# The last feed-forward block multiplies the high part of a weight tile with the high and low parts of its input in one 512-column product, and VectorE adds the two halves

## The chip, the cores and the metric

The kernel runs on one core of one Trainium2 chip. The metric is device time in microseconds (us) of one execution of the whole program, as the median of several runs. The core has five instruction streams that matter here: TensorE (PE in the rows, with its weight loads apart as PEld), VectorE (DVE), ScalarE (ACT), GpSimd (POOL) and SyncE, which issues most of the DMAs (SP).

## The reference

Two layers of a diffusion backbone over 256 latent and 256 context tokens, with a width of 1024. Each layer is a half-step SwiGLU block, a token mixer, and a second half-step SwiGLU block. Context tokens are needed until the second layer's mixer has read them, so the last feed-forward block sees the 256 latent tokens alone. That block is what the change is about:

```
def mod_input(z, mm, slot):
    return z * (1.0 + mm[:, 3 * slot + 1]) + mm[:, 3 * slot]
...
def swiglu(h, w1, w2):
    gate, up = jnp.split(h @ w1, 2, axis=-1)
    return (jax.nn.silu(gate) * up) @ w2
...
def ffn_sublayer(z, mm, slot, w1, w2, g, b):
    y = MACARON_WEIGHT * swiglu(mod_input(z, mm, slot), w1, w2)
    return gated_post_norm(z, y, mm, slot, g, b)
```

The hidden width is 2816, which is 22 chunks of 128; everything is float32.

## The kernel before

**Split products.** Activations are kept transposed: 128 features on the partitions, tokens along the free axis. TensorE gets float32 operands in its rounded float32r type. To keep float32's accuracy each operand is split into a high part (the value rounded to float32r, made by a cast on ScalarE) and a low part (value minus high part, a subtraction on VectorE). A product is then three matmuls into one PSUM bank, weights stationary and tokens moving: high weights times high input, low weights times high input, high weights times low input (`split_product`, lines 2019 to 2021, which appear in the rows as L2019, L2020 and L2021). A bank holds 512 float32 columns for each partition. Blocks that carry all 512 tokens use matmuls of 512 columns; the last block uses 256 columns of its bank.

**Units.** Weights come from HBM in units: a w1 unit is 128x1024 (8 tiles of 128x128, the contraction over the width), a w2 unit is 128x768 or 128x640 (6 and 5 tiles; two units make one output chunk with a contraction over 11 hidden chunks). SyncE loads them into a ring of 7 raw buffers, ScalarE casts the high part (L802) into a ring of 6, VectorE subtracts the low part (L1230). Semaphores tie these together: `lo_ready` tells TensorE that unit n is split, `w_used` tells the others that TensorE is done with it. The order on every engine is written out by hand; each engine runs its stream strictly in that order.

**The feed-forward block** (`ffn(fi)` on each engine, fi = 3 for the last one) has two halves of 11 hidden chunks. For each hidden chunk j (`hidden_step`) TensorE makes two units of products, the gate chunk and the up chunk, in two of four banks that go round (`jbank`). ScalarE takes Silu of the gate bank into tmp_a (L898); VectorE multiplies it with the up bank into tmp_b (L1464) and so frees both banks (`hraw_ready`); ScalarE casts the high part of h (L904), VectorE subtracts the low part (L1467). Between these ScalarE casts and VectorE subtracts two weight units, each four to five units ahead of TensorE. In the first half of a block ScalarE also prepares the residual (L854). Then come 8 output chunks (`oc`) of 11 products each. VectorE adds each of them, times its gate column, to the residual hz (`sum_z`, L1312), and in the second half adds it to a running sum for the norm (L1323), while ScalarE squares it (L864). The first four units of the first half go through `first_four` (L2138), which follows the norm chunk by chunk. After the last output chunk comes the final norm and the output.

Of the kernel before, what the change touches and what calls it, by code (L numbers as in the profile page):

```python
# [7 lines left out]
ALU = mybir.AluOpType  # L8
# [90 lines left out]
SUB_OF_FFN = (0, 2, 3, 5)  # L99

# [115 lines left out]
def make_plan():  # L216
# [111 lines left out]
    "par_in", "first_cols", "first_used", "first_sums", "first_read", "first_turned", "zeroed", "first_hi", "first_lo", "filter_in", "taps_in", "window_in", "dft0_in",  # L328
# [7 lines left out]
    "silu_ready", "hraw_ready", "hhi_ready", "h_ready",  # L336
# [5 lines left out]
    "spectrum", "spectrum_read", "odd_kept", "tap_norm", "tap_norm_read",  # L342
# [13 lines left out]
def hybrid_trunk(nc, x_t, par_d, w1_d, w2_d, ada_d, ew_d, ev_d, eo_d, ow_d, ov_d, oo_d, gu_d,  # L356
# [4 lines left out]
    with ExitStack() as ctx:  # L361
# [31 lines left out]
        a_hi = put("a_hi", [P, KC, T], F32R)  # L393
        A_LO = top[0]
        a_lo = put("a_lo", [P, KC, T], F32R)
# [22 lines left out]
        h_hi = put("h_hi", [P, HH, T], F32R, at=X + 24 * K)  # L418
        h_lo = put("h_lo", [P, HH, T], F32R, at=X + 46 * K)
        tmp_a = put("tmp_a", [P, 2, T], at=X + 68 * K)  # L420
        tmp_b = put("tmp_b", [P, 2, T], at=X + 72 * K)
        sq = put("sq", [P, 2, T], at=X + 76 * K)
        sum1 = put("sum1", [P, T], at=X + 80 * K)
# [347 lines left out]
        def _(act):  # L771
# [4 lines left out]
            act.dma_start(fw3[:], fw3_d).then_inc(s["taps_in"], 16)  # L776
# [434 lines left out]
        def _(dve):  # L1211
# [87 lines left out]
            def sum_z(m, c, j, half=1, group=None):  # L1299
# [9 lines left out]
                ws = groups(m) if group is None else (group,)  # L1309
                for w in ws:  # L1310
# [143 lines left out]
            def ffn(fi):  # L1454
                _, _, _, nt, adas = FFNS[fi]

                def hidden_step(n, m, j, pieces):

                    split_to(n + AHEAD + 1)
                    for p in pieces[:1]:  # L1460
                        add_ada(a, p)
                    dve.wait_ge(s["silu_ready"], m + 1)
                    dve.wait_ge(s["w_used"], n + 2)
                    V.tensor_tensor(tmp_b[:, m % 2, 0:nt], tmp_a[:, m % 2, 0:nt], jbank(j0 + n - n0 + 1)[:, 0:nt],  # L1464
                                    ALU.mult).then_inc(s["hraw_ready"], 1)
# [164 lines left out]
            def filter_scale():  # L1630

                dve.wait_ge(s["tap_norm"], 1)
                V.tensor_scalar(stat[:, 0, 0:YC], fbank(11)[:, 0:YC], RMS_EPS, None, ALU.add)\
# [1180 lines left out]
```

## Time and profile before

| | |
|---|---|
| median of 3 runs | 1705.17 us (1705.17 to 1707.12) |
| the profiled execution | 1705.41 us |
| its span, first to last instruction | 1703.6 us |
| mean granted TensorE clock over the span | 0.994 of full |
| TensorE busy | 1669.2 us (98%) |
| VectorE busy | 1157.8 us (68%) |
| ScalarE busy | 697.4 us (41%) |
| the last block on TensorE, from its first unit behind `first_four` to its last output | 1511.4 to 1689.6 us |

How to read it: the profiled execution's 1705.41 us stands beside the median of 1705.17 us, and 1.8 us of it lie outside of the span. Busy times are of work, not of waits. TensorE's matmuls overlap (the next one starts before the record of the last one ends), so what one costs in a stream is the distance from start to start, and not its duration.

### The profile page before, as it was taken

The numbers are of one execution on the slowest core, as the hardware profiler recorded it, in microseconds if no ns is written. First come the engines' busy times: TensorE is split into PE (matmuls) and PEld (weight loads), VectorE is DVE, ScalarE is ACT, GpSimd is POOL, SyncE is SP. The second block draws the span as 40 slices with busy tenths as digits, with TensorE's granted clock in tenths as the row PEclk, the third lists the DMA queues.
The fourth block names the chain that finished last, engine by engine and source line by source line (L and its number), as shares of the span: only waits on it lengthen the run. The fifth ranks groups of instructions, "written<-read, shape, count | busy, mean of one in ns | idle before, by whom it ended". The sixth has DMA issues, their size and how long they took to land. (4 is left out here: it accounts for less than half of the span.)

```text
span 1703.6 us, 24401 instructions
## 1 busy us (share of the span) xinstructions
PE 1669.2 (98%) x9588; PEld 1428.1 (84%) x9588; DVE 1157.8 (68%) x1797; ACT 697.4 (41%) x1117; POOL 71.1 (4%) x59
## 2 busy tenths in 40 slices
PE   7999999999999999999999999999999999999997
PEld 4788888889887888888888898888888888889997
DVE  5477948978576877778533476878466687765556
ACT  4443232225645436422222246322322277564443
POOL 1000000001000020000000010000000110200001
PEclk9999999999999999999999999999999999989998
DMA  9665546632321231654322334554465341245653
GB/s 317 239 210 175 164 156 223 207 95 83 103 78 60 72 126 67 206 179 155 114 96 88 89 121 149 198 168 147 162 221 186 98 149 62 89 139 166 203 163 110
DMA packets 86856, 248.43 MB, mean 146 GB/s; under 512 B 8836, under 2 KB 24869, under 8 KB 86742
## 3 DMA queue, kind: packets, MB, share of 16 engines
q1 hardware_dynamic: 86360, 245.98, 44.0%
q8 instruction: 76, 1.25, 0.3%
q0 software_dynamic: 160, 0.46, 0.1%
q10 hardware_dynamic: 222, 0.43, 0.1%
q14 instruction: 38, 0.31, 0.1%
HBM read 245.79 MB, written 1.05 MB: 145 GB/s over the span
## 5 line engine op out<-in xcount | busy, mean ns | idle before, releaser
L2019 PE MATMUL bank<-a_hi,w_hi 128*128 128x512 f32 (+1 forms) x1528 | 555.9, 364 | 2.3 <-DVE a_lo L1534 1.4
L2021 PE MATMUL bank<-a_lo,w_hi 128*128 128x512 f32 (+1 forms) x1528 | 553.8, 362 | 0.0
L2020 PE MATMUL bank<-a_hi,w_lo 128*128 128x512 f32 (+1 forms) x1528 | 553.8, 362 | 0.0
L1230 DVE TENSOR_TENSOR w_lo<-raw,w_hi 128x1024 fp32r<-128x1024 f32 (+1 forms) x338 | 381.7, 1129 | 171.7 <-ACT w_hi L802 165.0
L802 ACT CAST w_hi<-raw 128x1024 fp32r<-128x1024 f32 (+1 forms) x338 | 320.5, 954 | 163.8 <-DMA raw<-in_dram 159.7
L2019 PEld LDWEIGHTS bank<-a_hi,w_hi 128*128 128x128 f32 x1528 | 288.4, 189 | 49.2 <-issue 1.4
L2021 PEld LDWEIGHTS bank<-a_lo,w_hi 128*128 128x128 f32 x1528 | 288.4, 189 | 44.8
L2020 PEld LDWEIGHTS bank<-a_hi,w_lo 128*128 128x128 f32 x1528 | 288.5, 189 | 44.1
L1248 DVE SCALAR_TENSOR_TENSOR acc<-ada,scol,acc 128x1024 f32<-128x1024 f32 x189 | 234.8, 1279 | 4.5 <-DMA ada<-in_dram 2.3
L2019 PE MATMUL bank<-h_hi,w_hi 128*128 128x512 f32 (+1 forms) x638 | 230.2, 361 | 0.0
L2021 PE MATMUL bank<-h_lo,w_hi 128*128 128x512 f32 (+1 forms) x638 | 229.6, 360 | 0.0
L2020 PE MATMUL bank<-h_hi,w_lo 128*128 128x512 f32 (+1 forms) x638 | 229.5, 360 | 0.0
L904 ACT CAST h_hi<-tmp_b 128x512 fp32r<-128x512 f32 (+1 forms) x88 | 49.9, 567 | 326.3 <-DVE tmp_b L1464 326.3
L2021 PEld LDWEIGHTS bank<-h_lo,w_hi 128*128 128x128 f32 x638 | 120.5, 189 | 18.2
L2019 PEld LDWEIGHTS bank<-h_hi,w_hi 128*128 128x128 f32 x638 | 120.5, 189 | 18.0
L2020 PEld LDWEIGHTS bank<-h_hi,w_lo 128*128 128x128 f32 x638 | 120.5, 189 | 17.9
L1312 DVE SCALAR_TENSOR_TENSOR hz<-bank,acol,hz 128x256 f32<-128x256 f32 x136 | 61.2, 479 | 108.6 <-PE bank L2021 108.6
L898 ACT ACTIVATE tmp_a<-bank 128x512 f32<-128x512 f32 (+1 forms) x88 | 47.7, 543 | 189.5 <-PE bank L2021 183.3
L742 POOL TENSOR_TENSOR sum<-sum,sq 128x256 f32<-128x256 f32 (+1 forms) x41 | 63.1, 1538 | 1358.2 <-ACT sq L864 1358.1
L1464 DVE TENSOR_TENSOR tmp_b<-tmp_a,bank 128x512 f32<-128x512 f32 (+1 forms) x88 | 54.5, 620 | 78.1 <-PE bank L2021 77.9
L1467 DVE TENSOR_TENSOR h_lo<-tmp_b,h_hi 128x512 fp32r<-128x512 f32 (+1 forms) x88 | 55.1, 626 | 55.7 <-ACT h_hi L904 55.7
L864 ACT ACTIVATE sq<-hz 128x256 f32<-128x256 f32 (+1 forms) x51 | 25.4, 498 | 130.4 <-DVE hz L1312 130.3
(315 smaller groups left out, 1795.9 us busy)
## 6 DMA issues: line engine op xcount, KB each, us to landing
raw<-in_dram SPq DMA_DIRECT2D x229, 512.0 KB, 3.6
ada<-in_dram SPq DMA_DIRECT2D x120, 512.0 KB, 3.9
raw<-in_dram SPq DMA_DIRECT2D x64, 384.0 KB, 3.1
raw<-in_dram SPq DMA_DIRECT2D x64, 320.0 KB, 2.9
first<-in_dram SPq DMA_DIRECT2D x32, 256.0 KB, 6.3
first<-in_dram SPq DMA_DIRECT2D x8, 512.0 KB, 11.4
hz<-in_dram SPq DMA_DIRECT2D x4, 512.0 KB, 7.6
out_dram<-hz SPq DMA_DIRECT2D x8, 128.0 KB, 1.7
```

The lines of the kernel that those rows point to most:

```text
L742: g.tensor_tensor(sum2[:, cols], sum2[:, cols], sq[:, c % 2, cols], ALU.add).then_inc(s["s2_added"], 1)
L802: A.copy(hi_of(n)[:, 0:cols], raw[:, n % RING, 0:cols]).then_inc(s["hi_ready"], 1)
L898: A.activation(tmp_a[:, m % 2, 0:nt], jbank(j0 + n - n0)[:, 0:nt], ACT.Silu)\
L904: A.copy(h_hi[:, j, 0:nt], tmp_b[:, m % 2, 0:nt]).then_inc(s["hhi_ready"], 1)
L1230: V.tensor_tensor(lo_of(n)[:, 0:cols], raw[:, n % RING, 0:cols], hi_of(n)[:, 0:cols].bitcast(F32), ALU.subtract).then_inc(s["lo_ready"], 1)
L1248: ins = V.scalar_tensor_tensor(acc[:, w, cols], ada[:, p % 2, :], scol[:, w, k:k + 1], acc[:, w, cols], ALU.mult, ALU.add)
L1312: ins = V.scalar_tensor_tensor(hz[:, c, cols], jbank(j)[:, cols], acol[:, m, w, 2, c:c + 1], hz[:, c, cols], ALU.mult, ALU.add)
L1464: V.tensor_tensor(tmp_b[:, m % 2, 0:nt], tmp_a[:, m % 2, 0:nt], jbank(j0 + n - n0 + 1)[:, 0:nt], ALU.mult).then_inc(s["hraw_ready"], 1)
L1467: V.tensor_tensor(h_lo[:, j, 0:nt], tmp_b[:, m % 2, 0:nt], h_hi[:, j, 0:nt].bitcast(F32), ALU.subtract).then_inc(s["h_ready"], 1)
L2019: pe.matmul(dst, w_at(0), x_at(0), start=first, stop=False, skip_group_check=shared)
L2020: pe.matmul(dst, w_at(1), x_at(0), start=False, stop=False, skip_group_check=shared)
L2021: return pe.matmul(dst, w_at(0), x_at(1), start=False, stop=last, skip_group_check=shared)
```

## The change

In the last block (those with fewer than 512 tokens) high and low input of a contraction chunk are laid out so that one access covers both: `a_both` and `h_both` hold high and low part at the places where `a_hi`, `a_lo`, `h_hi` and `h_lo` lay. The new `paired_product` makes two matmuls of what were three: high weights times (high input, low input), 512 columns in two pieces of 256 from two places in SBUF, over the whole bank; then low weights times high input, 256 columns, onto the first half of the bank. The bank's two halves have to be added afterwards. For a hidden chunk ScalarE copies the second half to `side`, VectorE adds it to the first half, for gate and for up, and Silu and the product then read SBUF. For an output chunk `sum_z` adds both halves to hz, one after the other. Not changed are the first four units (hidden chunks 0 and 1 of the first half) and the last output chunk. That leaves 18 + 22 paired w1 units of 8 products and 8 + 7 paired output chunks of 11, 485 products in all. Beside it, the load of fw3 at the very start counts on `filter_in` instead of a semaphore of its own, and the first matmul of the program waits for it too.

```diff
+def paired_step(fi, half, j):
+    return FFNS[fi][3] < T and (half == 1 or j >= 2)
+def paired_output(fi, half, oc):
+    return FFNS[fi][3] < T and not (half == 1 and oc == KC - 1)
...
-                    p.job(("w_used", n), ("hraw_ready", m + 1))
+                    paired = paired_step(fi, half, j)
+                    p.job(("w_used", n), ("pair_summed", 2 * PAIRED.index((fi, half, j)) + g + 1) if paired else ("hraw_ready", m + 1))
...
-            act.dma_start(fw3[:], fw3_d).then_inc(s["taps_in"], 16)
+            act.dma_start(fw3[:], fw3_d).then_inc(s["filter_in"], 16)
...
                     act.wait_ge(s["w_used"], n + 1)
-                    A.activation(tmp_a[:, m % 2, 0:nt], jbank(j0 + n - n0)[:, 0:nt], ACT.Silu)\
-                        .then_inc(s["silu_ready"], 1)
-                    split_to(n + AHEAD + 1)
+                    if paired_step(fi, half, j):
+                        at = 2 * PAIRED.index((fi, half, j))
+                        A.copy(side[:, 0, m % 2, :], jbank(j0 + n - n0)[:, SEQ:T]).then_inc(s["side_ready"], 1)
+                        split_to(n + AHEAD + 1)
+                        act.wait_ge(s["pair_summed"], at + 1)
+                        A.activation(tmp_a[:, m % 2, 0:nt], tmp_a[:, m % 2, 0:nt], ACT.Silu).then_inc(s["silu_ready"], 1)
+                        act.wait_ge(s["w_used"], n + 2)
+                        A.copy(side[:, 1, m % 2, :], jbank(j0 + n - n0 + 1)[:, SEQ:T]).then_inc(s["side_ready"], 1)
+                        if j < HH - 1:
+                            split_to(n + AHEAD + 2)
...
+                if m == SUB_OF_FFN[3] and paired_output(3, half, c):
+                    link(V.scalar_tensor_tensor(hz[:, c, 0:SEQ], jbank(j)[:, SEQ:T], acol[:, m, 0, 2, c:c + 1],
+                                                hz[:, c, 0:SEQ], ALU.mult, ALU.add))
...
+                    if paired_step(fi, half, j):
+                        at = 2 * PAIRED.index((fi, half, j))
+                        dve.wait_ge(s["side_ready"], at + 1)
+                        V.tensor_tensor(tmp_a[:, m % 2, 0:nt], side[:, 0, m % 2, :], jbank(j0 + n - n0)[:, 0:nt],
+                                        ALU.add).then_inc(s["pair_summed"], 1)
+                        split_to(n + AHEAD + 1)
+                        dve.wait_ge(s["side_ready"], at + 2)
+                        V.tensor_tensor(tmp_b[:, m % 2, 0:nt], side[:, 1, m % 2, :], jbank(j0 + n - n0 + 1)[:, 0:nt],
+                                        ALU.add).then_inc(s["pair_summed"], 1)
+                        if j < HH - 1:
+                            split_to(n + AHEAD + 2)
+                        dve.wait_ge(s["pair_summed"], at + 2)
+                        dve.wait_ge(s["silu_ready"], m + 1)
+                        V.tensor_tensor(tmp_b[:, m % 2, 0:nt], tmp_a[:, m % 2, 0:nt], tmp_b[:, m % 2, 0:nt],
+                                        ALU.mult).then_inc(s["hraw_ready"], 1)
...
+            def paired_product(j, w_at, both, k, first, last):
+                out = jbank(j)[:].rearrange("p (a t) -> p a t", a=2)
+                pe.matmul(out, w_at(0), both[:, :, k, 0:SEQ], start=first, stop=False, skip_group_check=True)
+                return pe.matmul(jbank(j)[:, 0:SEQ], w_at(1), both[:, 0, k, 0:SEQ], start=False, stop=last,
+                                 skip_group_check=True)
...
-                pe.wait_ge(s["filter_in"], 48)
+                pe.wait_ge(s["filter_in"], 64)
```

On TensorE, where `first_four` ends and unit 4 of the last block begins, these rows stood before:

```order
L2138 MATMUL bank<-a_hi,w_hi 128x256
L2138 MATMUL bank<-a_hi,w_lo 128x256
L2138 MATMUL bank<-a_lo,w_hi 128x256
L2019 MATMUL bank<-a_hi,w_hi 128x256
L2020 MATMUL bank<-a_hi,w_lo 128x256
L2021 MATMUL bank<-a_lo,w_hi 128x256
```

and these stand there now:

```order
L2188 MATMUL bank<-a_both,w_hi 128x256 x2
L2188 MATMUL bank<-a_both,w_lo 128x256
L2188 MATMUL bank<-a_both,w_hi 128x256
L2077 MATMUL bank<-a_both,w_hi 128x512
L2078 MATMUL bank<-a_both,w_lo 128x256
```

Nothing moved; from unit 4 on a product is a 512-column and a 256-column matmul.

On ScalarE, one hidden chunk of the first half before (Silu, cast of a weight unit, residual, cast of h, cast of a weight unit):

```order
L898 ACTIVATE tmp_a<-bank 128x256
L802 CAST w_hi<-raw 128x1024
L854 ACTIVATE hz<-hz,hcol 128x256
L904 CAST h_hi<-tmp_b 128x256
L802 CAST w_hi<-raw 128x1024
```

and now:

```order
L915 COPY side<-bank 128x256
L817 CAST w_hi<-raw 128x1024
L918 ACTIVATE tmp_a<-tmp_a 128x256
L920 COPY side<-bank 128x256
L817 CAST w_hi<-raw 128x1024
L869 ACTIVATE hz<-hz,hcol 128x256
L930 CAST h_both<-tmp_b 128x256
```

The second cast of a unit moved ahead of the cast of h, behind a copy that waits for the up unit; Silu now waits for VectorE.

On VectorE, the start of the second half before (end of the outputs, then hidden chunk 0):

```order
L1230 TENSOR_TENSOR w_lo<-raw,w_hi 128x1024 x2
L1312 SCALAR_TENSOR_TENSOR hz<-bank,acol,hz 128x256
L1230 TENSOR_TENSOR w_lo<-raw,w_hi 128x1024 x3
L1464 TENSOR_TENSOR tmp_b<-tmp_a,bank 128x256
L1467 TENSOR_TENSOR h_lo<-tmp_b,h_hi 128x256
```

and now:

```order
L1337 SCALAR_TENSOR_TENSOR hz<-bank,acol,hz 128x256
L1341 SCALAR_TENSOR_TENSOR hz<-bank,acol,hz 128x256
L1256 TENSOR_TENSOR w_lo<-raw,w_hi 128x1024 x2
L1491 TENSOR_TENSOR tmp_a<-side,bank 128x256
L1256 TENSOR_TENSOR w_lo<-raw,w_hi 128x1024
L1495 TENSOR_TENSOR tmp_b<-side,bank 128x256
L1256 TENSOR_TENSOR w_lo<-raw,w_hi 128x1024
L1501 TENSOR_TENSOR tmp_b<-tmp_a,tmp_b 128x256
L1512 TENSOR_TENSOR h_both<-tmp_b,h_both 128x256
```

The subtraction for unit 4 stood ahead of every wait for the half's own products; now it stands behind the add of unit 0's two halves, and that of unit 5 behind the add of unit 1's.

## Rows read from the trace of the kernel before

**Rows 1.** The page: the span, then busy us, share of the span, instructions.

```profile
span 1703.6 us, 24401 instructions
PE 1669.2 (98%) x9588; PEld 1428.1 (84%) x9588; DVE 1157.8 (68%) x1797; ACT 697.4 (41%) x1117; POOL 71.1 (4%) x59
```

**Rows 2.** The last block's stretch: busy us (instructions) by engine, granted clock, DMA share.

```profile
core 0: us, PE busy (x) PEld busy (x) DVE busy (x) ACT busy (x) POOL busy (x), PEclk, DMA share, GB/s
1511.40:1689.60 178.20, 178.20 (x1487) 178.20 (x1487) 104.97 (x136) 84.04 (x128) 7.72 (x6) 1.00 0.56 174
```

**Rows 3.** The chain that ended last, 1511.4 to 1689.6, and its piece before.

```profile
by line: PE bank L2019 33.3%; PE bank L2020 33.3%; PE bank L2021 33.3%
...
1499.80 11.60 PE bank L2138 x87
```

**Rows 4.** Timeline of ScalarE: Silu of two hidden chunks running, 512 tokens (start, duration).

```profile
1244.63 0.60 ACT L898 ACTIVATE tmp_a<-bank 128x512 f32<-128x512 f32 x1 [3.07 <-PE bank L2021]
...
1255.52 0.60 ACT L898 ACTIVATE tmp_a<-bank 128x512 f32<-128x512 f32 x1 [3.07 <-PE bank L2021]
```

**Rows 5.** Timeline of TensorE where 512 columns give way to 256.

```profile
1361.16 0.39 PE L2021 MATMUL bank<-h_lo,w_hi 128*128 128x512 f32 x1
1361.38 0.28 PE L2019 MATMUL bank<-h_hi,last_hi 128*128 128x256 f32 x1
1361.50 0.28 PE L2020 MATMUL bank<-h_hi,last_lo 128*128 128x256 f32 x1
```

**Rows 6.** Timeline of TensorE where 256 columns give way to 512.

```profile
1379.47 0.28 PE L2021 MATMUL bank<-h_lo,last_hi 128*128 128x256 f32 x1
1379.59 0.40 PE L2562 MATMUL bank<-w_hi,a_hi 128*128 128x512 f32 x1
1379.82 0.40 PE L2563 MATMUL bank<-w_lo,a_hi 128*128 128x512 f32 x1
```

**Rows 7.** Timeline of TensorE: 512 columns moved in four pieces of 128.

```profile
1396.56 0.39 PE L2562 MATMUL bank<-w_hi,a_hi 128*128 128x512 f32 x1
1396.78 0.39 PE L2563 MATMUL bank<-w_lo,a_hi 128*128 128x512 f32 x1
```

**Rows 8.** Groups by line and form, 1511.4 to 1689.6: busy us, mean ns | idle before.

```profile
L1230 DVE TENSOR_TENSOR w_lo<-raw,w_hi 128x1024 fp32r<-128x1024 f32 x39 | 47.8, 1225 | 24.8 <-ACT w_hi L802 24.3
L802 ACT CAST w_hi<-raw 128x1024 fp32r<-128x1024 f32 x39 | 40.6, 1042 | 6.5 <-DMA raw<-in_dram 6.5
...
L904 ACT CAST h_hi<-tmp_b 128x256 fp32r<-128x256 f32 x22 | 9.0, 407 | 41.2 <-DVE tmp_b L1464 41.2
L1464 DVE TENSOR_TENSOR tmp_b<-tmp_a,bank 128x256 f32<-128x256 f32 x21 | 8.8, 420 | 8.6 <-PE bank L2021 8.6
L898 ACT ACTIVATE tmp_a<-bank 128x256 f32<-128x256 f32 x21 | 8.0, 383 | 17.4 <-PE bank L2021 17.4
...
L1312 DVE SCALAR_TENSOR_TENSOR hz<-bank,acol,hz 128x256 f32<-128x256 f32 x15 | 7.3, 484 | 19.9 <-PE bank L2021 19.9
```

**Rows 9.** Timeline of VectorE: weight units 5 and 6, then two hidden chunks.

```profile
1512.53 2.56 DVE L1230 TENSOR_TENSOR w_lo<-raw,w_hi 128x1024 fp32r<-128x1024 f32 x2 [0.52 <-ACT w_hi L802]
1515.00 0.41 DVE L1464 TENSOR_TENSOR tmp_b<-tmp_a,bank 128x256 f32<-128x256 f32 x1
...
1519.31 0.41 DVE L1464 TENSOR_TENSOR tmp_b<-tmp_a,bank 128x256 f32<-128x256 f32 x1
```

**Rows 10.** Timeline of VectorE: one output chunk of the second half.

```profile
1682.09 0.48 DVE L1312 SCALAR_TENSOR_TENSOR hz<-bank,acol,hz 128x256 f32<-128x256 f32 x1 [0.86 <-PE bank L2021]
```

**Rows 11.** Timelines of TensorE and VectorE where the second half's outputs begin.

```profile
1658.13 0.28 PE L2019 MATMUL bank<-h_hi,w_hi 128*128 128x256 f32 x1
...
1659.29 0.42 DVE L1467 TENSOR_TENSOR h_lo<-tmp_b,h_hi 128x256 fp32r<-128x256 f32 x1 [0.47 <-ACT h_hi L904]
```

**Rows 12.** DMA queue of par and fw3, 3 to 4 us: packets, MB; the first matmul.

```profile
q10 hardware_dynamic: 56, 0.18, 53.4%
...
5.35 0.68 PE L2272 MATMUL bank<-feats,fw 33*64 33x256 f32 x1 [5.35 <-DMA fw<-in_dram]
```

More of the change, by code:

```diff
@@ L99 @@
 SUB_OF_FFN = (0, 2, 3, 5)
+def paired_step(fi, half, j):
+    return FFNS[fi][3] < T and (half == 1 or j >= 2)
+def paired_output(fi, half, oc):
+    return FFNS[fi][3] < T and not (half == 1 and oc == KC - 1)
+PAIRED = [(fi, half, j) for fi in range(len(FFNS)) for half in range(2) for j in range(HH) if paired_step(fi, half, j)]
 STEPS = HH + KC
@@ L392, in hybrid_trunk @@
         A_HI = top[0]
-        a_hi = put("a_hi", [P, KC, T], F32R)
-        A_LO = top[0]
-        a_lo = put("a_lo", [P, KC, T], F32R)
+        A_LO = A_HI + KC * T * 4
+        a_both = put("a_both", [P, 2, KC, T], F32R)
+        a_hi, a_lo = a_both[:, 0], a_both[:, 1]
         last_hi, last_lo = [], []
@@ L422, in hybrid_trunk @@
         sq = put("sq", [P, 2, T], at=X + 76 * K)
+        side = put("side", [P, 2, 2, SEQ], at=X)
         sum1 = put("sum1", [P, T], at=X + 80 * K)
@@ L1457, in hidden_step @@
                 def hidden_step(n, m, j, pieces):
[L1459 to L1465, printed above, removed]
+                    if paired_step(fi, half, j):
[3 more added lines that the diff above has]
+                                        ALU.add).then_inc(s["pair_summed"], 1)
+                        split_to(n + AHEAD + 1)
+                        dve.wait_ge(s["side_ready"], at + 2)
[7 more added lines that the diff above has]
+                                        ALU.mult).then_inc(s["hraw_ready"], 1)
+                    else:
+                        split_to(n + AHEAD + 1)
+                        for p in pieces[:1]:
+                            add_ada(a, p)
+                        dve.wait_ge(s["silu_ready"], m + 1)
+                        dve.wait_ge(s["w_used"], n + 2)
+                        V.tensor_tensor(tmp_b[:, m % 2, 0:nt], tmp_a[:, m % 2, 0:nt], jbank(j0 + n - n0 + 1)[:, 0:nt],
+                                        ALU.mult).then_inc(s["hraw_ready"], 1)
                     dve.wait_ge(s["hhi_ready"], m + 1)
@@ L2169, in first_four, with paired_unit @@
                         ins.then_inc(s["w_used"], 1)
+            def paired_unit(n, j):
+                unit_split(n)
+                for k in range(KC):
+                    ins = paired_product(j, w_tile(n, k), a_both, k, k == 0, k == KC - 1)
+                ins.then_inc(s["w_used"], 1)
             def ffn(fi):
@@ L2183, in ffn @@
                             bank_read(pe, j0 + u)
-                            project(n0 + u, j0 + u, nt)
+                            if nt == T:
+                                project(n0 + u, j0 + u, nt)
+                            else:
+                                paired_unit(n0 + u, j0 + u)
                     for u in range(4, 2 * HH):
                         bank_read(pe, j0 + u)
-                        project(n0 + u, j0 + u, nt)
+                        if nt == T:
+                            project(n0 + u, j0 + u, nt)
+                        else:
+                            paired_unit(n0 + u, j0 + u)
                         if fi == half == 0 and u == 4:
@@ L2208, in ffn @@
                                 pe.wait_ge(s["h_ready"], m0 + HH)
-                            ins = split_product(jbank(j1 + oc)[:, 0:nt], w_tile(n, k), tokens(H_IN, i, nt),
-                                                i == 0, i == HH - 1)
+                            if paired_output(fi, half, oc):
+                                ins = paired_product(j1 + oc, w_tile(n, k), h_both, i, i == 0, i == HH - 1)
+                            else:
+                                ins = split_product(jbank(j1 + oc)[:, 0:nt], w_tile(n, k), tokens(H_IN, i, nt),
+                                                    i == 0, i == HH - 1)
                             if i in (UW2[0] - 1, HH - 1):
```

18 lines of the change are left out of this document (9 added, 9 removed).

## The prediction

> **What bounds the kernel now.** I read the page first: TensorE is busy for 98% of the span, VectorE for 68%, ScalarE for 41% [rows 1]. An average says little, so next the stretch that the change touches, from the first unit that it alters to the last output chunk: TensorE runs through all of its 178.20 us at a full clock, while VectorE is busy for 104.97 us and ScalarE for 84.04 us [rows 2]. The chain that ended last agrees: in this stretch it is made of the three matmul lines and nothing else, and it enters the stretch at 1499.80 + 11.60 = 1511.40 us [rows 3]. So time is gained here only by shortening TensorE's stream, and lost only if something new makes TensorE wait.
>
> The question is then what a matmul costs in such a stream. The last block has 1584 of them (22 units of 24 and 8 outputs of 33, twice); less the 96 of the first four units, 1488 fill 178.20 us: 0.1198 us each at 256 columns [rows 2]. Single starts show 0.12 us (1361.38 to 1361.50) [rows 5]. For 512 columns, two Silus lie 1255.52 - 1244.63 = 10.89 us apart, and two units of 24 matmuls lie between them: 0.2269 us each [rows 4]. Twice 256 columns cost 0.2396 us, once 512 costs 0.2269 us. At 2.4 GHz the columns alone would take 0.1067 and 0.2133 us, so either size carries about 0.0133 us that does not depend on its columns. This fixed part is all that the change can save: TensorE moves just as many columns as before, with one matmul and one weight load fewer per product.
>
> **The change on TensorE.** A product cost 3 x 0.120 = 0.360 us; now it costs 0.227 + 0.120 = 0.347 us, if the two sizes keep their prices when they take turns and if the 512 columns may come from two places. Both have rows. After a 512-column matmul the next, of 256, starts 0.22 to 0.23 us later [rows 5]; after one of 256 the next, of 512, starts 0.12 us later and the one behind it 0.23 us after that [rows 6]. A matmul that moves 512 columns in four pieces of 128 out of a weight tile is followed after 0.22 to 0.23 us too [rows 7]; two pieces should do no worse. The gain is 3 x 0.120 - (0.2269 + 0.120) = 0.0131 us for each of 485 products: **6.4 us**.
>
> A rule of the Trainium skill speaks against this. The page "TensorE: Matmul & The Clock Gate", section "Wait — 56ns, not 53.3ns?", has the starts of warm back-to-back matmuls N / 2.4 GHz plus about 2.5 ns apart. By it a saved matmul gives back 2.5 ns, 485 of them 1.2 us, and the change would be lost in the noise. The rows above contradict it for this operand type: 13 ns, not 2.5.
>
> **The change on the other engines**, per hidden chunk (two units). TensorE took 48 x 0.12 = 5.76 us, now 16 x 0.347 = 5.55 us. Added are two copies on ScalarE from PSUM, which I price as the Silu that reads the same 256 columns, 0.38 us each, and two adds on VectorE as the product that reads PSUM, 0.42 us each [rows 8]. Were they free, or did they cost twice that, it would matter only through the loop that the two engines make together, since neither is full: VectorE has some 2 x 1.23 + 4 x 0.42 = 4.1 us of work in 5.55 us.
>
> The loop: cast of h 0.41, copy 0.38, cast of a unit 1.04, then on VectorE its subtraction 1.23. Meanwhile ScalarE does Silu 0.38, the second copy 0.38, and the second cast 1.04, which ends 1.80 us after the first cast; VectorE's second add fits in ahead of it, then subtraction 1.23 and product 0.42. That is 0.41 + 0.38 + 1.04 + 1.80 + 1.23 + 0.42 = 5.28 us [rows 8]. The same counting gives 0.41 + 1.04 + 0.38 + 1.04 + 1.23 + 0.42 = 4.52 us for the old loop, and the trace has 1519.31 - 1515.00 = 4.31 us where it ran unhindered [rows 9], since records overlap a little. So the new loop takes 5.0 to 5.3 us against TensorE's 5.55: the engines keep up, with a margin cut from 1.45 us to some 0.4.
>
> What is queued behind the new waits is the splitting of weight units, and TensorE waits for that. It is tightest at the start, where VectorE comes late out of the norm. Unit 5's subtraction is the first of two in 2.56 us from 1512.53, so ready at 1513.8 [rows 9]; TensorE, which begins unit 4 at 1511.40 [rows 3], now wants it at 1511.40 + 8 x 0.347 = 1514.18 instead of 1514.28. 0.4 us are left. Unit 8 is the first behind a new wait. It was ready when the product of 1519.31 began [rows 9]; now an add of 0.42 us goes ahead of it, so 1519.7, and TensorE wants it at 1511.40 + 4 x 2.776 = 1522.5, with 2.8 us in hand. From then on the loop gains on TensorE. Banks come free earlier than before for the gate, since the add and not the product frees them.
>
> At a half's end TensorE needs the last h at the 11th product of output chunk 0. The low part of it now ends at 1659.29 + 0.42 = 1659.71, which is 1.58 us after the outputs begin at 1658.13 [rows 11]. A copy and an add go ahead of it: 1.58 + 0.38 + 0.42 and some 0.1 for two handovers, 2.5 us. It is wanted after 10 x 0.347 = 3.47 us. One microsecond is left. In the outputs VectorE idled 0.86 us in each chunk of 33 x 0.12 = 3.96 us [rows 10]. The chunk is now 11 x 0.347 = 3.82 us with 0.48 us more work [rows 8]; 0.86 - 0.14 - 0.48 leaves 0.2 us. The units split there have over a microsecond in hand, so a small overshoot would not reach TensorE. Loads follow TensorE's progress, 4% faster, at a DMA share of 0.56 [rows 2]; hidden. The tail is as it was: the last output chunk is not paired, and its 3.96 us hide the sum of the one before. At the start the new wait is for fw3: its queue's last packets fall between 3 and 4 us, while the first matmul waited for another load until 5.35 us [rows 12]. Free; had it to wait, it would be by less than the 1 us that a queue's packets took.
>
> **Sum.** The profiled execution took 1705.41 us, 1703.6 in the span and 1.8 around it; less 6.4 gives 1699.0. The median before is 0.24 us lower, so the forecast is **1698.8 us**. Its own range is 1697.8 to 1700.2: a microsecond or so of small waits on the one side, and 2 ns less for each of 485 products on the other.
>
> **The rivals.**
>
> *The loop of ScalarE and VectorE becomes the bound* (slower). It has 10 steps a half, and TensorE first uses up the 2.8 us in hand at unit 8. A loop of L us costs 10 (L - 5.55) - 2.8 a half. To turn the gain of 6.4 into a loss of 3.4 us both halves together must cost 9.8: L = 6.3, a full microsecond over my sum, about 0.1 us on each of its ten steps. At L = 6.4 it would cost 2 x (8.5 - 2.8) = 11.4 us: 1710.2 us. For it speaks only that the copies are new; against it, that the same counting overstated the old loop. 5%.
>
> *The two-piece operand pays its fixed part per piece.* Then 512 columns cost 0.240 and a product 0.360: nothing gained, 1705.2 us. The four-piece rows speak against it [rows 7], though there the pieces lie 1 KB apart and here 16 to 22 KB. 6%; and if a jump cost over 20 ns it would be slower, 3.4 us and more: 1708.6 us and above, 2%.
>
> *Most of the fixed part is not the instruction's.* Of the 13 ns only a fifth, say, would go with a matmul, and the rest would stay with a product however it is cut, hanging on its bank or its columns: 1705.2 - 0.2 x 6.4 = 1703.9 us. The comparison of 0.2396 with 0.2269 excludes the columns, and matmuls that take turns in size leave little room for the bank [rows 6]. 3%. The rule of the page named above would put the time there.
>
> *The fixed part vanishes from one of the two matmuls*, say because the longer one hides the whole weight load behind it: 0.333 us a product, 13.1 us gained, 1692.1 us. The trace shows either order at the full price [rows 5, 6]. 5%.
>
> *Partial waits*: some of the thin margins (0.4 us at unit 5, 0.2 us in the outputs) turn into waits of 1 to 3 us in all, 1700 to 1702 us. 8%.
>
> **The numbers.** The forecast has what is left, 71%. This measurement can tell 0.2%, 3.4 us, from no change. Faster by more than that: 71 + 5 + 8 less 1 that falls short: 83%. Within it: 6 + 3 + 1, 10%. Slower: 5 + 2, 7%. The range takes in the partial waits and, on the other side, a third of the larger gain: 1696.5 to 1702.0 us.
>
> **What would show it.** After: 485 matmul pairs whose starts lie 0.227 and 0.120 us apart; the stretch from unit 4 to the last output 6.4 us shorter, with TensorE idle for nothing in it; copies near 0.38 us, adds near 0.42; the sum to hz twice, 0.48 each; everything ahead of 1511 us unmoved. Wrong would be: idle time of TensorE behind a subtraction of a weight unit, or 0.240 us behind the 512-column matmuls.

## The result: half of the forecast gain

| | before | after |
|---|---|---|
| median of 20 runs of each | 1706.51 us | 1702.88 us |
| lowest and highest | 1704.77 to 1709.22 us | 1701.0 to 1705.86 us |
| profiled execution, and its span | 1705.41, 1703.6 us | 1702.42, 1700.6 us |

The ratio after / before is 0.9979, 95% interval 0.9973 to 0.9984: 3.6 us faster, where 6.4 us had been forecast. The time is just above the range (1696.5 to 1702.0 us).

The page of the kernel after, against [rows 1]:

```profile
span 1700.6 us, 23526 instructions
PE 1666.9 (98%) x9103; PEld 1403.8 (83%) x9103; DVE 1178.4 (69%) x1852; ACT 709.1 (42%) x1157; POOL 71.2 (4%) x59
```

TensorE has 9588 - 9103 = 485 matmuls fewer, one for each product that was changed. VectorE and ScalarE have more to do, as the diff says. The stretch from unit 4 to the last output chunk, against [rows 2]:

```profile
1511.40:1686.50 175.10, 175.10 (x1003) 152.27 (x1003) 125.58 (x191) 95.77 (x168) 7.71 (x6) 1.00 0.59 177
```

TensorE is busy for all of its 175.10 us at the full clock. So nothing new makes it wait, and what is missing from the gain must lie in the stream itself. For that the stretch is read more sharply, from the first matmul of unit 4 to the first one of the norm. First the kernel before, then the kernel after, timelines of TensorE (start, duration):

```profile
1511.24 0.31 PE L2019 MATMUL bank<-a_hi,w_hi 128*128 128x256 f32 x1
...
1689.81 0.50 PE L2084 MATMUL bank<-ones,sum 128*128 128x1 f32 x4
```

```profile
1511.47 0.42 PE L2077 MATMUL bank<-a_both,w_hi 128*128 128x512 f32 x1
...
1686.83 0.50 PE L2134 MATMUL bank<-ones,sum 128*128 128x1 f32 x4
```

Before it takes 178.57 us, after 175.35 us: 3.2 us less. Between these two executions all of the gain is made here; unit 4 starts 0.23 us later in the second, and from the norm to the end both take 13.8 us. Inside the stretch, the pairs themselves in the kernel after (start, duration):

```profile
1560.26 0.40 PE L2077 MATMUL bank<-a_both,w_hi 128*128 128x512 f32 x1
1560.50 0.28 PE L2078 MATMUL bank<-a_both,w_lo 128*128 128x256 f32 x1
1560.61 0.40 PE L2077 MATMUL bank<-a_both,w_hi 128*128 128x512 f32 x1
1560.84 0.28 PE L2078 MATMUL bank<-a_both,w_lo 128*128 128x256 f32 x1
1560.96 0.40 PE L2077 MATMUL bank<-a_both,w_hi 128*128 128x512 f32 x1
1561.20 0.28 PE L2078 MATMUL bank<-a_both,w_lo 128*128 128x256 f32 x1
1561.32 0.40 PE L2077 MATMUL bank<-a_both,w_hi 128*128 128x512 f32 x1
```

Three pairs take 1561.32 - 1560.26 = 1.06 us, so a pair takes 0.353 us and not 0.347. In nanoseconds, which the trace keeps, the mean over the stretch is 353.4 ns a pair: 236.0 from a 512 to the next 256, and 117.3 from a 256 to the next 512. Before, a matmul of 256 took 120.0 ns. Then 3 x 120 - 353.4 = 6.6 ns is saved for each of 485 products, 3.2 us, which is what the stretch shows.

The work on the other engines came out close to its prices; only Silu, which now reads SBUF, took 0.42 us where 0.38 was counted. Groups of the stretch in the kernel after, against [rows 8] (busy us, mean ns | idle before):

```profile
L1501 DVE TENSOR_TENSOR tmp_b<-tmp_a,tmp_b 128x256 f32<-128x256 f32 x20 | 8.4, 419 | 0.1
L918 ACT ACTIVATE tmp_a<-tmp_a 128x256 f32<-128x256 f32 x20 | 8.3, 417 | 0.4 <-DVE tmp_a L1491 0.4
L1491 DVE TENSOR_TENSOR tmp_a<-side,bank 128x256 f32<-128x256 f32 x20 | 8.3, 415 | 0.3
...
L920 ACT COPY side<-bank 128x256 f32<-128x256 f32 x20 | 7.4, 371 | 15.0 <-PE bank L2078 15.0
L915 ACT COPY side<-bank 128x256 f32<-128x256 f32 x20 | 7.4, 368 | 1.4 <-PE bank L2078 1.4
L1341 DVE SCALAR_TENSOR_TENSOR hz<-bank,acol,hz 128x256 f32<-128x256 f32 x15 | 7.3, 484 | 0.5
L1337 DVE SCALAR_TENSOR_TENSOR hz<-bank,acol,hz 128x256 f32<-128x256 f32 x15 | 7.3, 484 | 10.4 <-PE bank L2078 10.4
```

### The profile page after: what moved, and what is told of

The parts are those of the page before. It is cut to its first block and busy times, and to the rows that moved or that the text cites. A ratio compares the mean times of both kernels' runs of the same rounds, so it can differ in the third digit from the quotient of the medians.

```text
span 1700.6 us, 23526 instructions
## 1 busy us (share of the span) xinstructions
PE 1666.9 (98%) x9103; PEld 1403.8 (83%) x9103; DVE 1178.4 (69%) x1852; ACT 709.1 (42%) x1157; POOL 71.2 (4%) x59
## 5 line engine op out<-in xcount | busy, mean ns | idle before, releaser
L2062 PE MATMUL bank<-a_both,w_hi 128*128 128x512 f32 (+1 forms) x1208 | 465.3, 385 | 2.3 <-DVE a_both L1579 1.5
L2064 PE MATMUL bank<-a_both,w_hi 128*128 128x512 f32 (+1 forms) x1208 | 463.3, 384 | 0.0
L2063 PE MATMUL bank<-a_both,w_lo 128*128 128x512 f32 (+1 forms) x1208 | 463.3, 384 | 0.0
L2062 PEld LDWEIGHTS bank<-a_both,w_hi 128*128 128x128 f32 x1208 | 227.0, 188 | 49.2 <-issue 1.5
L2064 PEld LDWEIGHTS bank<-a_both,w_hi 128*128 128x128 f32 x1208 | 227.0, 188 | 44.6
L2063 PEld LDWEIGHTS bank<-a_both,w_lo 128*128 128x128 f32 x1208 | 227.1, 188 | 44.2
L2062 PE MATMUL bank<-h_both,w_hi 128*128 128x512 f32 (+1 forms) x473 | 183.5, 388 | 0.0
L2064 PE MATMUL bank<-h_both,w_hi 128*128 128x512 f32 (+1 forms) x473 | 182.9, 387 | 0.0
L2063 PE MATMUL bank<-h_both,w_lo 128*128 128x512 f32 (+1 forms) x473 | 182.8, 387 | 0.0
L2077 PE MATMUL bank<-a_both,w_hi 128*128 128x512 f32 x320 | 113.2, 399 | 0.0
L2062 PEld LDWEIGHTS bank<-h_both,w_hi 128*128 128x128 f32 x473 | 88.8, 188 | 18.2
L2064 PEld LDWEIGHTS bank<-h_both,w_hi 128*128 128x128 f32 x473 | 88.8, 188 | 18.0
L2063 PEld LDWEIGHTS bank<-h_both,w_lo 128*128 128x128 f32 x473 | 88.8, 188 | 18.0
L1512 DVE TENSOR_TENSOR h_both<-tmp_b,h_both 128x512 fp32r<-128x512 f32 (+1 forms) x88 | 55.1, 626 | 55.7 <-ACT h_both L930 55.7
```

The costliest lines, as they stand in the source:

```text
L1512: V.tensor_tensor(h_lo[:, j, 0:nt], tmp_b[:, m % 2, 0:nt], h_hi[:, j, 0:nt].bitcast(F32), ALU.subtract).then_inc(s["h_ready"], 1)
L2062: pe.matmul(dst, w_at(0), x_at(0), start=first, stop=False, skip_group_check=shared)
L2063: pe.matmul(dst, w_at(1), x_at(0), start=False, stop=False, skip_group_check=shared)
L2064: return pe.matmul(dst, w_at(0), x_at(1), start=False, stop=last, skip_group_check=shared)
L2077: pe.matmul(out, w_at(0), both[:, :, k, 0:SEQ], start=first, stop=False, skip_group_check=True)
```

## The experiments

After the result, three theories could hold the missing 6.7 ns a pair (353.4 less the 346.7 of two matmuls at their own prices). The first says that the two places of the 512-column operand cost it (A in the texts on record). The second says that the turns from one size to the other do (B at first, D in the later texts). The third says that the copies and adds, new accesses to PSUM and SBUF beside the matmuls, slow TensorE down (C there). "Stretch" is always what it was above, from unit 4 to the norm. In single executions unit 4 starts anywhere from 1511.2 to 1515.2 us, in work ahead of the change that no edit here touches. One total is therefore loose by some 2 us either way, while the stretch agrees to 0.05 us where a kernel was profiled twice. Where a kernel stands below with one time alone, it was executed once, and its stretch is what counts.

### One contiguous operand

```diff
+        a_side = a_hi[:, :, SEQ:T]
+        h_side = h_hi[:, :, SEQ:T]
...
-                pe.matmul(out, w_at(0), both[:, :, k, 0:SEQ], start=first, stop=False, skip_group_check=True)
+                pe.matmul(jbank(j)[:], w_at(0), both[:, 0, k, :], start=first, stop=False, skip_group_check=True)
```

The low part is written right behind the high part of the same chunk (the last block uses only 256 of its 512 columns), so that the 512 columns are one run.

> The low part of the last block's input and of its hidden chunks is written directly behind the high part (into the unused token columns 256 to 511 of a_hi and h_hi), so that the 512-column matmul moves one contiguous run; all else as in the changed kernel, whose matmul pair takes 353 ns in its trace where 347 were forecast. Theory A (the operand's second place costs some 6.5 ns a matmul): the pair falls to 347 ns, the time to about 3.2 us below the changed kernel and 6.4 us below the one before, ratio 0.996 to the one before. Theory B (matmuls of two sizes taking turns cost it): the pair stays at 353 ns and the time where the changed kernel's is, ratio 0.998. Theory C (the copies and adds on PSUM and SBUF slow TensorE): as B.

Measured: ratio 0.9982, interval 0.9973 to 0.9991, median 1703.0 us against 1706.34; the stretch took 175.36 us. Timeline of TensorE:

```profile
1560.46 0.40 PE L2081 MATMUL bank<-a_both,w_hi 128*128 128x512 f32 x1
1560.70 0.28 PE L2082 MATMUL bank<-a_both,w_lo 128*128 128x256 f32 x1
1560.82 0.40 PE L2081 MATMUL bank<-a_both,w_hi 128*128 128x512 f32 x1
```

A pair costs 353.4 ns as in the kernel after. Two places cost nothing.

### Four places

```diff
+                out = jbank(j)[:].rearrange("p (a b t) -> p a b t", a=2, b=2)
+                k0 = max(k - 1, 0)
+                pe.matmul(out, w_at(0), both[:, :, k0:k0 + 2, 0:P], start=first, stop=False, skip_group_check=True)
```

The 512 columns come in four pieces of 128. It computes with 128 columns each of two neighbouring chunks in place of 256 of one.

> The changed kernel with the 512 columns taken from four places (128 columns of two neighbouring chunks, high and low part of each) instead of two. It computes with wrong columns; the instruction count and sizes are the same. Theory A, cost for each further piece: three jumps instead of one, the pair takes 347 + 3 x 6.5 = 366 ns and the span grows by 485 x 13 ns = 6.3 us to 1707 us. Theory A, cost for the long jump alone: one long jump of 16 or 22 KB stays, 353 ns, 1700.6 us. Theories B and C: 353 ns, 1700.6 us.

Measured: stretch 175.35 us, 353.4 ns a pair; the execution took 1704.81 us, with unit 4 starting at 1513.87. Pieces are free in this form: the first theory falls in both directions.

### No copies and no adds

```diff
-                    if paired_step(fi, half, j):
+                    if False:
...
-                if m == SUB_OF_FFN[3] and paired_output(3, half, c):
+                if False:
```

ScalarE and VectorE do what they did in the kernel before. The second halves of the banks are dropped, so the product of high weights and low input is left out of the result; TensorE still computes it.

> The changed kernel's TensorE stream with the ScalarE and VectorE steps of the kernel before: no copies, no adds, and one sum to hz, so that the half of each product that holds high weights times low input is left out of the result. Theories A and B: pair 353 ns and span 1700.6 us within 0.4 us, since the copies and adds are hidden. Theory C: pair 347 ns, span about 1697.5 us. If the longer loop of ScalarE and VectorE made TensorE wait anywhere, that wait would be gone here.

Measured: 1706.14 us, with unit 4 starting at 1515.19; the stretch took 175.35 us. Its window:

```profile
1515.20:1690.30 175.10, 175.10 (x1004) 152.26 (x1002) 104.85 (x136) 84.34 (x128) 7.71 (x6) 1.00 0.57 177
```

VectorE does 20.7 us and ScalarE 11.4 us less than in the kernel after, and TensorE's time in the window is the same 175.10 us. The third theory falls: the copies and adds are hidden entirely and slow nothing down.

### All 512s of a unit first, then its 256s

```diff
-                for k in range(KC):
-                    ins = paired_product(j, w_tile(n, k), a_both, k, k == 0, k == KC - 1)
+                for part in range(2):
+                    for k in range(KC):
+                        ins = half_product(part, j, w_tile(n, k), a_both, k, k == 0, k == KC - 1)
```

`half_product` makes the first or the second matmul of `paired_product`; output chunks are ordered in the same way within each weight unit, in runs of six and five.

> The changed kernel with each weight unit's eight (six, five) 512-column matmuls first and its 256-column ones behind them, so that the sizes no longer take turns; the operand keeps its two places. Theory A: the 512-column matmuls keep a distance of 233 ns, 6.5 ns over the usual 227, the 256-column ones 120 ns, the span stays within 0.5 us of the changed kernel's 1700.6 us. Theory B: 227 and 120 ns, the span falls by 3.2 us less a little for the two changes of size left in each unit. Theory C: as A in the sum, but spread over both sizes.

Measured: 1701.71 us, stretch 173.50 us. Timeline of TensorE (start, duration, and how many):

```profile
1560.10 2.00 PE L2085 MATMUL bank<-a_both,w_hi 128*128 128x512 f32 x8
1561.94 1.12 PE L2086 MATMUL bank<-a_both,w_lo 128*128 128x256 f32 x8
1562.89 1.55 PE L2085 MATMUL bank<-h_both,w_hi 128*128 128x512 f32 x6
```

Eight pairs take 1562.89 - 1560.10 = 2.79 us, 349.1 ns each in nanoseconds of the trace. 4.3 of the missing 6.7 ns come back with the order of the same matmuls alone. The rest stays, and is more than was expected: eight 512s in a row still take 1.84 us, 230 ns each and not 227, and the stretch is 1.9 us shorter than in the kernel after, not "3.2 us less a little".

> The kernel of the grouped run again, timed beside the next one: in each weight unit first all 512-column matmuls, then all 256-column ones. Theory D (each turn of size costs): its single profile had the stretch from first pair to last 2.3 us shorter than the changed kernel's, so the ratio to the kernel before is 0.9966 (5.7 us less), against 0.998 for the changed kernel. If the change of order costs elsewhere, at 0.998.

The same kernel timed: ratio 0.9973, interval 0.9962 to 0.9984, median 1702.85 us against 1707.08; stretch 173.53 us, 349.1 ns a pair. The interval holds both of the ratios that were expected, 0.9966 and 0.998, so the times alone decide nothing here; the stretch does.

### No turn of size at all: 384 and 384 columns

```diff
+                upper, lower = (jbank(j)[:, at:at + 384].rearrange("p (a t) -> p a t", a=2) for at in (P, 0))
+                pe.matmul(upper, w_at(0), both[:, :, k, 0:192], start=first, stop=False, skip_group_check=True)
+                return pe.matmul(lower, w_at(1), both[:, :, k, 0:192], start=False, stop=last, skip_group_check=True)
```

As many columns a pair, in two matmuls of one size. It computes with columns that don't belong together.

> The changed kernel with the pair's 768 columns cut into two matmuls of 384 instead of 512 and 256 (192 columns each of the high and of the low input, for the high and for the low weights; it computes with wrong columns). Number of matmuls, weight loads and columns are those of the changed kernel. Theory D: no turn of size, so 346.7 ns the pair (173.3 each), the stretch from first to last pair 3.2 us shorter than 171.04 us. Theory E: 353 ns, no shorter.

Measured: 1701.86 us, stretch 172.12 us. Timeline of TensorE:

```profile
1559.78 0.33 PE L2078 MATMUL bank<-a_both,w_lo 128*128 128x384 f32 x1
1559.95 0.33 PE L2077 MATMUL bank<-a_both,w_hi 128*128 128x384 f32 x1
...
1562.55 0.33 PE L2078 MATMUL bank<-a_both,w_lo 128*128 128x384 f32 x1
```

16 matmuls take 1562.55 - 1559.78 = 2.77 us, and over the whole stretch a pair takes 346.7 ns: the full forecast. The stretch is 178.57 - 172.12 = 6.45 us shorter than before, and 485 x 13.3 ns is 6.45. This is the theory of the turns (D in the later texts) with nothing left over. Removing a matmul gives back all of its 13.3 ns, as long as its neighbours are of one size.

### Both matmuls of 512 columns

```diff
-                return pe.matmul(jbank(j)[:, 0:SEQ], w_at(1), both[:, 0, k, 0:SEQ], start=False, stop=last,
-                                 skip_group_check=True)
+                return pe.matmul(out, w_at(1), both[:, :, k, 0:SEQ], start=False, stop=last, skip_group_check=True)
```

It adds the product of the low parts to the result, which the others leave away.

> The changed kernel with both matmuls of a pair at 512 columns: the low weights now also meet the low input, which adds a term of no size to the result and 256 columns to each pair. Sizes no longer take turns; the operand keeps its two places and the high and low weights take turns as before. Theory D (what costs is the turn from a 256-column matmul to a 512-column one): both matmuls lie 227 ns apart, 454 ns the pair, so the stretch from the first pair to the last is 485 x (454 - 353.4) = 48.8 us longer. Theory E (what costs is one of the pair's operands, or high weights followed by low ones with a wide operand): 460 ns the pair, 52 us longer.

Measured: 1753.65 us, stretch 223.88 us, 48.5 us more than the kernel after, by the first of the two theories in the text (48.8) and not the second (52). Timeline of TensorE:

```profile
1560.03 0.39 PE L2077 MATMUL bank<-a_both,w_hi 128*128 128x512 f32 x1
1560.26 0.39 PE L2078 MATMUL bank<-a_both,w_lo 128*128 128x512 f32 x1
1560.48 0.39 PE L2077 MATMUL bank<-a_both,w_hi 128*128 128x512 f32 x1
```

A 512-column matmul from two places costs 226.7 ns when all are of 512, the price in [rows 4]. So the size that was forecast was right, and so was that of 256; only their mixture costs more.

### Smaller turns: 448 and 320 columns

```diff
+                upper, lower = (jbank(j)[:, a:b].rearrange("p (a t) -> p a t", a=2) for a, b in ((64, T), (0, 320)))
+                pe.matmul(upper, w_at(0), both[:, :, k, 0:224], start=first, stop=False, skip_group_check=True)
+                return pe.matmul(lower, w_at(1), both[:, :, k, 0:160], start=False, stop=last, skip_group_check=True)
```

Here too the columns are not those of the reference.

> The changed kernel with the pair's 768 columns cut into 448 and 320 instead of 512 and 256 (it computes with wrong columns), sizes taking turns at every matmul. With 384 and 384 the pair took 346.7 ns. If the price of a turn grows with the difference in size: 350 ns and a stretch of 173.7 us. If any change of size costs it: 353.4 ns, 175.35 us. If 256 columns is the trouble: 346.7 ns, 172.1 us.

Measured: 1701.66 us, stretch 173.73 us, 350.0 ns a pair. Timeline of TensorE:

```profile
1560.27 0.37 PE L2077 MATMUL bank<-a_both,w_hi 128*128 128x448 f32 x1
...
1561.67 0.37 PE L2077 MATMUL bank<-a_both,w_hi 128*128 128x448 f32 x1
```

Four pairs lie between these two, 1.40 us. The price above 346.7 ns is 3.3 ns for sizes that are 128 columns apart, 6.7 for 256 and nothing for 0: at these three points it grows with the difference of the sizes.

### Runs of two

```diff
+                for k0 in range(0, KC, 2):
+                    for part in range(2):
+                        for k in (k0, k0 + 1):
+                            ins = half_product(part, j, w_tile(n, k), a_both, k, k == 0, k == KC - 1)
```

The output chunks, with six and five products in a unit, go in twos as well, and the fifth by itself.

> The changed kernel with two 512-column matmuls and then their two 256-column ones: half as many turns of size. In the run with eight and eight, a unit of eight pairs took 2793 ns, 20 ns over eight times 346.7, which is 2.5 ns a pair; with turns at every matmul the excess is 6.7 ns a pair. Theory D with a fixed price per turn of 6.7 ns: 350.0 ns a pair. Theory D with a price of 20 ns per turn once the runs are long, less when short: between 350 and 352 ns a pair. Theory E: 353 ns.

Measured: 1700.76 us, stretch 173.06 us, 348.4 ns a pair. Timeline of TensorE:

```profile
1560.21 0.63 PE L2085 MATMUL bank<-a_both,w_hi 128*128 128x512 f32 x2
1560.68 0.39 PE L2086 MATMUL bank<-a_both,w_lo 128*128 128x256 f32 x2
...
1562.30 0.63 PE L2085 MATMUL bank<-h_both,w_hi 128*128 128x512 f32 x2
```

Six pairs in 2.09 us. That is less than any theory in the text had (350.0 ns, 350 to 352, 353), and cheaper than runs of eight, though it turns four times as often: the price isn't simply one per turn.

> The kernel with runs of two (two 512-column matmuls, then their two 256-column ones), timed. Its single profile had 348.4 ns the pair and the stretch from unit 4 to the norm at 173.06 us, against 175.35 us of the changed kernel and 178.57 us before. If the stretch is all that differs, the ratio to the kernel before is 1 - 5.5 / 1707 = 0.9968.

The same kernel timed: ratio 0.9971, interval 0.996 to 0.9982, median 1701.16 us against 1705.99; stretch 173.04 us. It is the shortest of the kernels that neither leave out nor change a part of the computation, by 2.3 us of the stretch against the kernel after; the two ratios, each against runs of before on its own chip, have intervals that overlap, so it is the stretch that tells them apart.

### Runs of four, and of sixteen

The run of four is the edit above with 4 for 2; in the outputs its runs are four and two, and four and one.

> The same with runs of four. Measured so far, in excess of 346.7 ns a pair: runs of one 6.7, of two 1.7, of eight 2.5, of sixteen 1.25 ns. If a turn costs a fixed 20 ns once a run is long enough, runs of four cost 5 ns a pair (351.7); if short runs are cheaper because the engine has not settled, less than 2 ns (348.5).

Measured: 1703.48 us (unit 4 starting at 1513.81), stretch 174.04 us, 350.8 ns a pair. Timeline of TensorE:

```profile
1560.14 1.09 PE L2085 MATMUL bank<-a_both,w_hi 128*128 128x512 f32 x4
1561.07 0.63 PE L2086 MATMUL bank<-a_both,w_lo 128*128 128x256 f32 x4
...
1562.95 1.09 PE L2085 MATMUL bank<-a_both,w_hi 128*128 128x512 f32 x4
```

Runs of four cost more than runs of two and of eight; the price lies between the two that were expected (351.7 and 348.5). For sixteen, the gate and the up unit of a hidden chunk are taken together:

```diff
+            def paired_units(n, j):
+                for part in range(2):
+                    for u in range(2):
+                        if part == 0:
+                            bank_read(pe, j + u)
+                            unit_split(n + u)
+                        for k in range(KC):
+                            ins = half_product(part, j + u, w_tile(n + u, k), a_both, k, k == 0, k == KC - 1)
```

> As the grouped kernel, with gate and up unit of a hidden chunk taken together: sixteen 512-column matmuls, then sixteen 256-column ones (the last chunk of a half and the outputs as in the grouped kernel). Theory D with 20 ns per turn: 9 + 10 turns fewer, 0.4 us less than the grouped kernel, ratio 0.9964. Against it: ScalarE and VectorE get the gate chunk 1.8 us later than before; if that makes TensorE wait at a bank or a split unit, the stretch is longer than the grouped kernel's and the wait shows in the trace.

Measured: ratio 0.9975, interval 0.9966 to 0.9985, median 1702.79 us against 1707.08; stretch 174.04 us, 347.9 ns a pair where both units come in one go (5567 ns for 16). It has the best price of a long run and still a longer stretch than runs of eight (173.50), since one wait is new. Timelines of TensorE and of VectorE at unit 5:

```profile
1513.11 2.04 PE L2085 MATMUL bank<-a_both,w_hi 128*128 128x512 f32 x8
1515.78 1.61 PE L2085 MATMUL bank<-a_both,w_hi 128*128 128x512 f32 x6 [0.63 <-DVE w_lo L1256]
```

```profile
1514.41 2.55 DVE L1256 TENSOR_TENSOR w_lo<-raw,w_hi 128x1024 fp32r<-128x1024 f32 x2 [0.53 <-ACT w_hi L817]
```

The second unit is now wanted after 8 x 0.230 = 1.8 us instead of 8 x 0.353 = 2.8, and the first of these two subtractions ends only at about 1515.7. That is the thin margin at unit 5 of which the prediction spoke, and here it is overdrawn by 0.6 us of idle time, some 0.9 us in starts.

### The prices side by side

| matmuls of a stream of 512s and 256s | ns a pair | above 346.7 |
|---|---|---|
| taking turns singly (the kernel after, and with one or four pieces, and without adds) | 353.4 | 6.7 |
| runs of 2 | 348.4 | 1.7 |
| runs of 4 | 350.8 | 4.1 |
| runs of 8 | 349.1 | 2.4 |
| runs of 16 | 347.9 | 1.2 |
| 448 and 320 singly | 350.0 | 3.3 |
| 384 and 384 | 346.7 | 0 |

The rows with runs are read where the runs are whole, in the w1 units of eight products. Over the whole stretch, with the shorter runs of the outputs in it, runs of 2, 4 and 8 come to 348.7, 350.7 and 349.6 ns.

Shown is that the missing half of the gain goes to the turns from one size to the other and to nothing else that was tried. What makes a turn dear isn't settled. Runs of 8 and of 16 pay about 20 ns for each time around: some 27 ns more over the first five of the 512s in a row (233, 236, 228, 232 or 233, and 231 ns, then 227), and 8 less over the first two of the 256s (113 and 119 ns, then 120). Runs of two pay 3.4 ns for each time around, and runs of four 16. No rule of one price per turn gives that order. A turn needs no writing of two sizes over one another in a bank, as a pair does it, to be dear: six 512s in the kernel before, which form no pairs, start with nearly the same distances behind 256s (shown in the next section). Nor is it that high and low weights take turns, which they do at 384 and 384 columns too, at no price. No experiment here separates the weight loads from the moving data in it.

## Why the prediction was half right

**What held.** TensorE's stream bounds the stretch, before and after, and it waits for nothing in it. The columns in two pieces cost nothing. The copies took 0.37 us (0.38 forecast), the adds 0.42 (0.42), and the sums to hz twice 0.48. The start cost nothing, with the first matmul at 5.05 us against 5.35 [rows 12]; the tail took as long as before.

The thin places held, each about as forecast. Timeline of VectorE in the kernel after, against [rows 9]:

```profile
1512.78 2.55 DVE L1256 TENSOR_TENSOR w_lo<-raw,w_hi 128x1024 fp32r<-128x1024 f32 x2 [0.53 <-ACT w_hi L817]
...
1518.22 0.41 DVE L1491 TENSOR_TENSOR tmp_a<-side,bank 128x256 f32<-128x256 f32 x1
1518.56 1.22 DVE L1256 TENSOR_TENSOR w_lo<-raw,w_hi 128x1024 fp32r<-128x1024 f32 x1
...
1522.70 0.41 DVE L1491 TENSOR_TENSOR tmp_a<-side,bank 128x256 f32<-128x256 f32 x1
...
1527.49 0.41 DVE L1491 TENSOR_TENSOR tmp_a<-side,bank 128x256 f32<-128x256 f32 x1
```

Unit 5 is split at 1512.78 + 1.22 = 1514.0, and its first matmul starts at 1514.32: 0.3 us in hand, where 0.4 was forecast. The forecast took 1511.40 for the start of unit 4, which is where the record of the matmul before it ends; in the kernel before the unit starts at 1511.24, and by that start 0.2 us would have been forecast. The 0.1198 us of a matmul comes from the same boundary and is 0.1200 from start to start, too small a difference to matter. Unit 8's subtraction, behind the first new add, ends at 1519.78 (1519.7). One time around the loop of ScalarE and VectorE takes 1522.70 - 1518.22 = 4.48 us and then 1527.49 - 1522.70 = 4.79, both under the 5.0 to 5.3 forecast; TensorE needs 16 x 0.353 = 5.65 for the same chunk.

At the second half's end, against [rows 11], the subtraction for the last h on VectorE, and TensorE where the outputs begin and where they want it:

```profile
1657.62 0.43 DVE L1512 TENSOR_TENSOR h_both<-tmp_b,h_both 128x256 fp32r<-128x256 f32 x1 [0.47 <-ACT h_both L930]
```

```profile
1655.66 0.40 PE L2077 MATMUL bank<-h_both,w_hi 128*128 128x512 f32 x1
...
1659.19 0.40 PE L2077 MATMUL bank<-h_both,w_hi 128*128 128x512 f32 x1
```

It is there 1658.05 - 1655.66 = 2.4 us after the outputs begin (2.5 forecast) and wanted after 3.53. In the later output chunks VectorE idles for 0.27 us each, against [rows 10], where 0.2 was left in the forecast:

```profile
1683.06 0.48 DVE L1337 SCALAR_TENSOR_TENSOR hz<-bank,acol,hz 128x256 f32<-128x256 f32 x1 [0.27 <-PE bank L2078]
```

**What failed** is the term of the pair: "a product cost 3 x 0.120 = 0.360 us; now it costs 0.227 + 0.120 = 0.347 us, if the two sizes keep their prices when they take turns". They don't: it measured 353.4 ns. The two prices are right where a size stands alone (226.7 in the kernel with 512s only, 120 before, 346.7 for a pair of 384s), and the condition is what failed. The gain was 3.2 us and not 6.4. The rest of the miss is the base: the median of the kernel before was 1706.51 us beside the runs of after and 1705.17 in the times shown. 1698.8 + 3.2 + 1.3 is 1703.3, and 1702.88 was measured.

The rows that were read for the condition were single distances, with starts rounded to 10 ns, where the dispute was over 6.7 ns. In [rows 5] and in [rows 6] stands one change of size each, and the 0.23 us between the two 512s of [rows 6] was taken for the usual 0.227. The same timeline goes on:

```profile
1380.06 0.39 PE L2562 MATMUL bank<-w_hi,a_hi 128*128 128x512 f32 x1
1380.29 0.40 PE L2563 MATMUL bank<-w_lo,a_hi 128*128 128x512 f32 x1
1380.52 0.62 PE L2567 MATMUL bank<-w_hi,a_lo 128*128 128x512 f32 x2
1380.98 0.39 PE L2084 MATMUL bank<-ones,sum 128*128 128x1 f32 x3
```

The six 512s behind the turn take 1380.98 - 1379.59 = 1.39 us, 0.232 each and not 0.227. In nanoseconds of the trace their starts lie 234, 235, 229, 232, 231 and 228 apart, nearly as they do behind the turns to runs of 8 and of 16 in the experiments, and the first 256 behind the turn in [rows 5] is followed after 113 ns, not 120. So the trace of the kernel before already showed that a turn has a price, some 20 ns there and back. It did not show what a stream pays in which every matmul turns: by the experiments that is 6.7 ns a pair, and at 20 ns there would have been no gain at all. The price of the turns was put at nothing, and these rows gave no ground for that.

The rival with a time near the result, that most of the fixed part stays with the product (1703.9 us), had the wrong mechanism: the even sizes give all of it back. That the operand pays per piece fell with the contiguous operand, and the copies and adds had no part in it. The rival of partial waits also lay near (1700 to 1702 us), and there were none.

Of the price per matmul, the even sizes gave 13.3 ns back for each one removed. The Trainium skill has 2.5 ns beyond the columns for a warm matmul in "TensorE: Matmul & The Clock Gate", section "Wait — 56ns, not 53.3ns?"; by it, as an estimate, that kernel would have gained 485 x 2.5 ns = 1.2 us. Its stretch is 6.45 us shorter, so the trace disagrees for these float32r matmuls, each with a weight load of its own. Which of the two makes the difference isn't shown.

## What to carry to other kernels

In a stream that TensorE fills, a matmul saved by joining two gives back the fixed part of one (13.3 ns here), and the sizes of what remains decide how much of it is kept: of equal sizes all, of 512 and 256 taking turns half, and in runs of two 11.4 of 13.3 ns over the stretch. A price per instruction read where its neighbours are alike is good for such a stream alone. For a new mixture look for rows of the mixture, or at least for a change of neighbour, and read some ten instructions behind it as one distance, since single distances are rounded. If a price shows there but no row has the mixture, keep it as a cost with two ends. When the result is missing a few ns per instruction, compare whole stretches between two fixed events, since the totals of single runs scatter by more than the effect.

## What the hardware showed unexpectedly

- A turn between sizes costs time beyond both prices: 6.7 ns a pair for 512 and 256, 3.3 for 448 and 320, 0 for 384 and 384. It isn't monotone in the length of the runs (1, 2, 4, 8, 16: 6.7, 1.7, 4.1, 2.4, 1.2 ns a pair).
- Behind a turn from 256 to 512 columns the first five 512s are slow, by some 27 ns in all, in kernels with runs of 8 and of 16 and at 1379.59 us of the kernel before.
- The moving operand may come in one piece, in two or in four at no cost: 353.4 ns a pair each time.
- TensorE's pace didn't depend on 32 us more or less of ScalarE and VectorE work on PSUM and SBUF beside it: 175.35 us either way.
